# GpSimd waits for the coefficients of a chunk before its masks and decay products

### What is the reference?

```python
g = jnp.cumsum(blocks(g), axis=-1)
decay = jnp.exp(jnp.where(incl, g[..., :, None] - g[..., None, :], -jnp.inf))
k_beta = k * beta[..., None]
lmat = jnp.where(strict, jnp.einsum('bhnid,bhnjd->bhnij', k_beta, k) * decay, 0.0)
tmat = lax.linalg.triangular_solve(lmat + eye, jnp.broadcast_to(eye, lmat.shape), left_side=True, lower=True)
u = jnp.einsum('bhnij,bhnjv->bhniv', tmat, v * beta[..., None])
w = jnp.einsum('bhnij,bhnjd->bhnid', tmat, k_beta * jnp.exp(g)[..., None])
...
def step(s, xs):
    v_new = u_c - jnp.einsum('bhid,bhdv->bhiv', w_c, s)
    ...
    s = s * jnp.exp(g_last)[..., None, None] + jnp.einsum('bhid,bhiv->bhdv', k_dec, v_new)
```

### What was edited?

GpSimd, once it has computed `rs` of chunk c+2, waits for the mark "nle" of the same chunk, which VectorE sets when it has written the last of the three coefficients. Everything behind it on GpSimd (C5, gm_hi, gm_lo, Sd, C4) comes after that wait. No arithmetic is changed.

```diff
@@ -783,6 +783,7 @@
                 if live(c + 2):
                     DVE.wait(pool, c + 2, "sse")
                     POOL.done(pool.tensor_tensor(rs[:], sse[:], mhalf[:], ALU.pow), c + 2, "rs")
+                    DVE.wait(pool, c + 2, "nle")
                 if c == -2:
                     query_squares()
                 if live(c + 1):
```

### What did one profiled run look like?

The page is one execution under the profiler, slowest core; times in us unless marked ns, Lnnn a source line. Parts: engine busy times, 40 slices in busy tenths (PEclk is TensorE's granted clock), DMA queues, the critical chain, the costliest instruction groups (busy, mean ns, idle before and its releaser), DMA issues. The chain is left out here.

```text
span 1190.7 us, 15734 instructions; the slowest of 8 cores (1171.1 to 1190.7 us)
## 1 busy us (share of the span) xinstructions
PE 1068.5 (90%) x6312; PEld 927.4 (78%) x6312; DVE 525.0 (44%) x980; ACT 319.3 (27%) x780; POOL 183.1 (15%) x115
## 2 busy tenths in 40 slices
PE   5989999999999999999955888888988679999895
PEld 4758888888888888888854788787888658886895
DVE  5874124434333333334204677777666832221112
ACT  5631021211111111111013255445644522221001
POOL 3630000000000000000013444444311510000000
PEclk9989999999999999999988889998999789999998
DMA  7337333344434433423475644523111840000771
GB/s 217 125 104 207 92 91 91 103 123 109 132 110 131 98 91 91 129 91 95 121 187 113 180 87 93 138 52 73 39 36 44 186 163 1 1 1 1 253 282 41
DMA packets 75079, 128.74 MB, mean 108 GB/s; under 512 B 17632, under 2 KB 50336, under 8 KB 72704
## 3 DMA queue, kind: packets, MB, share of 16 engines
q1 hardware_dynamic: 63392, 114.56, 35.9%
q10 hardware_dynamic: 11616, 13.19, 3.1%
HBM read 110.97 MB, written 15.55 MB: 106 GB/s over the span
## 5 line engine op out<-in xcount | busy, mean ns | idle before, releaser
L487 PE MATMUL proj_acc<-proj_hn_hi,proj_w_hi 128*128 128x512 f32 (+1 forms) x672 | 269.3, 401 | 19.7 <-DVE proj_w_lo L382 14.0
L487 PE MATMUL proj_acc<-proj_hn_lo,proj_w_hi 128*128 128x512 f32 (+1 forms) x672 | 266.5, 397 | 0.0
L487 PE MATMUL proj_acc<-proj_hn_hi,proj_w_lo 128*128 128x512 f32 (+1 forms) x672 | 266.3, 396 | 0.0
L382 DVE TENSOR_TENSOR proj_w_lo<-proj_w_raw,proj_w_hi 128x512 fp32r<-128x512 f32 (+1 forms) x84 | 70.8, 851 | 259.7 <-ACT proj_w_hi L327 259.6
L487 PEld LDWEIGHTS proj_acc<-proj_hn_hi,proj_w_hi 128*128 128x128 f32 (+1 forms) x672 | 126.0, 187 | 52.5 <-issue 15.9
L487 PEld LDWEIGHTS proj_acc<-proj_hn_hi,proj_w_lo 128*128 128x128 f32 (+1 forms) x672 | 126.0, 187 | 31.4 <-issue 1.1
L487 PEld LDWEIGHTS proj_acc<-proj_hn_lo,proj_w_hi 128*128 128x128 f32 (+1 forms) x672 | 126.2, 188 | 30.2 <-issue 0.8
L327 ACT CAST proj_w_hi<-proj_w_raw 128x512 fp32r<-128x512 f32 (+1 forms) x84 | 50.5, 610 | 281.8 <-PE proj_acc L487 218.3
L531 PE MATMUL proj_acc<-proj_hn_own,proj_w_raw 128*128 128x147 f32 (+1 forms) x832 | 108.3, 289 | 1.2 <-DMA proj_w_raw<-in_w_tiles 1.2
L531 PEld LDWEIGHTS proj_acc<-proj_hn_own,proj_w_raw 128*128 128x128 f32 x832 | 107.1, 189 | 2.8 <-issue 1.4
L310 POOL COPY proj_tails<-proj_region 128x3 f32<-128x3 f32 x24 | 4.5, 187 | 506.6 <-DVE proj_region L415 506.6
(11 more groups left out here) (269 smaller groups left out, 1584.5 us busy)
## 6 DMA issues: line engine op xcount, KB each, us to landing
proj_w_raw<-in_w_tiles SPq DMA_DIRECT2D x96, 512.0 KB, 8.5
mixo_ring<-in_w_out_tiles SPq DMA_DIRECT2D x14, 1024.0 KB, 7.2
proj_region<-in_xT SPq DMA_DIRECT2D x16, 512.0 KB, 4.8
gdn_Lrep<-scratch_blocks SPq DMA_DIRECT2D x16, 512.0 KB
scratch_k<-proj_act_out ACTq DMA_DIRECT2D x8, 512.0 KB, 8.3
scratch_v<-proj_act_out ACTq DMA_DIRECT2D x8, 512.0 KB, 8.3
gdn_kv<-scratch_k SPq DMA_DIRECT2D x8, 512.0 KB, 6.6
gdn_kv<-scratch_v SPq DMA_DIRECT2D x8, 512.0 KB, 7.9
```

Source lines behind the costliest of these rows:

```text
L382: DVE.done(dve.tensor_tensor(w_lo[:, i % SPLIT, :, 0:n], raw_quarter(t, q)[:, :, 0:n], w_hi[:, i % SPLIT, :, 0:n].bitcast(F32), ALU.subtract),
L487: last = pe.matmul(acc_of(t, c)[0:n, :], w[:, i, k % QK, 0:n], h[:, k, cut(c)], start=(k == 0 and j == 0), stop=(k == KT - 1 and j == 2))
```

### What were the times without the change?

| | |
|---|---|
| time before, two runs | 1200.7 and 1243.04 us, median 1221.87 us |
| the profiled execution, its own time | 1192.46 us |
| its span, slowest core (6) | 1190.7 us |
| spans of the 8 cores | 1171.1 to 1190.7 us |
| TensorE matmul busy, over the span | 1068.5 us (90%) |
| VectorE / ScalarE / GpSimd busy | 525.0 / 319.3 / 183.1 us |
| the stretch of the delta rule (612 to 905 us) by slots: the slot at 752 to 782 us | 30 us, PE busy 24.81, VectorE 22.60, GpSimd 13.12 |

### Did it help?

The edit saved 1.6% of the run time.

The changed kernel took 1177.57 us (median of 11 executions, 1169.34 to 1247.83) against 1196.31 us for the kernel before (10 executions). The ratio is 0.984, with a 95% interval of 0.980 to 0.988: 19 us, or 1.6%, faster. The profiled executions went from 1192.46 to 1177.97 us, their slowest cores from 1190.7 to 1176.2 us.

A forecast was written before the change was run, and what follows sets the result against it. The prediction took a chain of waits between VectorE, ScalarE and TensorE to bound the delta rule's slots; removing 16.3 us of TensorE waits from 1192.5 us gave 1176 us, about 1184 us on the timed scale; forecast 1183 us, range 1169 to 1208.

The forecast's parts named there:

- VectorE is held off while GpSimd works on SBUF: Delta rule slots: kb, nlam and nle cost 5.9 us beside GpSimd's work; alone about 0.17 us each, 0.6 us with gaps.
- the 5.3 us by which the state comes earlier in each slot: New state some 5.3 us earlier; only TensorE's 3.46 us wait was at stake, its next operand being ready 2.8 us before it started.
- the gain is the wait itself, 16.3 us: TensorE's waits for the state's PSUM banks, 16.3 us in 5 slots, vanish and are the whole gain.
- the sum: 1192.5 - 16.3 = 1176 us against the profiled execution, about 1184 us against the faster of two timed runs.
- GpSimd's later masks cost nothing: GpSimd starts its masks 0.6 us later in a slot, and nobody waits for them there.
- the lower products and the new state would not be held up under GpSimd's reads: They overlap GpSimd's work but read PSUM; an add reading PSUM took its usual 0.69 us under mask C4.
- the case against: Lower products held off as kb was: the 5.3 us come back, later masks add 0.6 us in 8 slots, about 1205 us.
- the change lets VectorE's small work run alone: After rs, kb, nlam and nle run without GpSimd beside them, about 0.17 us each, 0.6 us with their gaps.
- The level: Point forecast of 1183 us, on the scale of the timed runs; about 1184 us against the faster of two.

### Why the prediction held, and where it was off

The main cause is shown: VectorE's three small coefficients of a chunk (kb, nlam and nle, 128x8 elements each) stood still while GpSimd read SBUF for its mask C5 and its decay products. They took 2.30, 1.82 and 1.82 us and take 0.17 each once GpSimd waits for them. So the new state comes earlier, and TensorE, which had waited 16.3 us in five slots for the PSUM banks that the state frees, no longer waits for them at all. With the wait kept and two more GpSimd products that read SBUF put ahead of it, kb and nlam took 2.31 and 2.29 us again and the ratio to the kernel before was 0.999; with fills of the same 4.7 us in their place, which read nothing, the coefficients took 0.17 us and the kernel 1175.55 and 1179.58 us in two executions. The Trainium skill, SBUF — State Buffer, section "Who interferes with whom", states that a VectorE instruction with two SBUF inputs contends with a GpSimd instruction that reads SBUF, and not with one that only writes it. By that rule kb, nlam and nle are held by products and not by fills; the traces agree, 2.3 against 0.17 us.

- That VectorE is held off while GpSimd works on SBUF: right for GpSimd's products, too wide for its writes. The fills write SBUF for 4.7 us, and kb, nlam and nle ran beside them in 0.17 us.
- That the 5.3 us by which the state comes earlier in each slot are worth only what TensorE waited: right as to where the slot's limit then lies. TensorE's first products of the solve moved from 8.85 to 5.3 us after the end of `rs`, no further, as the products ahead of them on TensorE end only then, and their operand is a copy of what those made. Moving the wait behind the mask C5, so that kb still takes 2.3 us, still took 12.6 of the 15.5 us of that core's wait away.
- That the gain is the wait itself, 16.3 us: incomplete. That the five slots became 16.2 us shorter in the mean of the cores is luck, for the sum had no term for the clock. In the kernel before, 29 of the 41 waits for the state on the eight cores were followed by slowed products. The 16 products behind the wait took up to 3.76 us in place of 2.02, at a granted clock of 0.54 in the window that was read. TensorE's work from there to the next products that use a copied operand took 7.65 to 9.25 us in place of 6.30, which came to 6.7 us a core. In the changed kernel cores 3, 4, 6 and 7 show nothing of it, and cores 2 and 5 0.3 us. With two more GpSimd products ahead of the wait for nle, which brought the waits for the state back, 36 of 48 were followed by slowed products; with the wait for nle put behind the mask, which left waits for the state of 0.2 to 1.5 us, none of 33 was.
- What took from the gain: on cores 0 and 1 the granted clock of 0.83, and on the others a longer wait elsewhere. TensorE's waits for R, a tile that VectorE writes for the products with the solved system, grew from 3.1 to 7.9 us on cores 4 to 7. There the wait for the state, 15.8 us, and the slowed products, 7.4 us, less the 4.9 us for R, make 18.3 us, and the five slots became 18.8 us shorter. What made the waits for R longer wasn't tried.
- That GpSimd's later masks cost nothing: right. They start 0.7 us later, and even with 4.7 us of fills ahead of them TensorE waited for none of them.
- That the lower products and the new state would not be held up under GpSimd's reads: right, and with it fell the case against, that they would be held as kb was, for 1205 us. The lower products take a median of 341 ns, beside 335 before. They have one input in PSUM and one in SBUF, beside a scalar of each partition, nlam, that lies in SBUF too; the same section of the Trainium skill states that a VectorE instruction with at most one SBUF input, outside its 2-port modes, doesn't contend with GpSimd, and the trace agrees with its 341 ns.
- That the change lets VectorE's small work run alone: incomplete. It named kb, nlam and nle only. In slots 4 and 5 VectorE writes two more small tiles behind nle, sqc and sq2, and sq2 now meets the mask C5: it went from 0.167 to 2.33 us. It costs nothing in the changed kernel, for in both slots the products of the solve still start without a wait for the state. It is no slack to build on: with two more GpSimd products ahead of the wait, the wait for the state was 4.7 and 4.1 us in those slots and 2.5 us or less in the others.
- The size: the sum counted 16.3 us, 1.4%; measured were 19 us, 1.6%. In the mean of the profiled cores 2.8 us lie outside the five slots: 1.5 in the two slots that fill the pipeline, 1.0 behind the last `rs` and 0.3 ahead of the first, and no run isolated these. In the filling slots the start-to-start times of single cores range over 29.1 to 36.4 us before and 28.3 to 35.1 after, so they may be scatter of their loads.
- The level: 1183 us was set from the faster of two timed executions, 1200.7 us. The kernel before has a median of 1196.31 in ten, so the start was some 4 us too high, and with the gain undersized by 2.4 us the time of 1177.57 lies 5 us under the point, inside the range of 1169 to 1208.

### What carries over to other kernels?

An instruction of a few elements that lasts about as long as its neighbour on GpSimd, as kb did with 2.30 us beside 2.35, may not be slow but held. Look for it in the durations, not in the idle times: here it showed as busy time, with min and median far apart (166 and 1818 ns for nle). A wait of 0.7 us on the engine that has slack, put so that the short dependent chain goes first, then buys what the long chain behind it waited for. Read that wait, not the durations saved, and read beside it how long TensorE's products take behind the wait: here 3.63 us instead of 2.02. Check every further small instruction behind the mark that is waited for.

### What did the runs show of the hardware beyond that?

The hold follows what a GpSimd instruction does, not merely that it lasts. GpSimd's power `rs` reads two SBUF tiles and takes 2.90 us, and VectorE's products with two SBUF inputs run through it unhindered. Changed kernel, core 4:

```profile
736.15 0.22 DVE L975 TENSOR_TENSOR gdn_prod<-gdn_Lrep,gdn_x 128x64 f32<-128x64 f32 x1 [0.81 <-DMA gdn_Lrep<-scratch_blocks]
...
737.22 0.24 DVE L975 TENSOR_TENSOR gdn_prod<-gdn_Lrep,gdn_x 128x80 f32<-128x80 f32 x1
...
737.90 2.90 POOL L785 TENSOR_TENSOR gdn_rs<-gdn_sse,gdn_mhalf 128x16 f32<-128x16 f32 x1 [12.86 <-DVE gdn_sse L935]
...
738.35 0.26 DVE L975 TENSOR_TENSOR gdn_prod<-gdn_Lrep,gdn_x 128x96 f32<-128x96 f32 x1
...
739.55 0.27 DVE L975 TENSOR_TENSOR gdn_prod<-gdn_Lrep,gdn_x 128x112 f32<-128x112 f32 x1
```

Ahead of `rs` 64 and 80 elements take 0.22 and 0.24 us, beside it 96 and 112 take 0.26 and 0.27: one slope, and nothing is held. The Trainium skill, SBUF — State Buffer, section "SBUF: two separate sides", states that whichever of the two starts first gets the shared ports for the whole instruction; for the masks that agrees, for this power of 16 elements the measurement differs, and why wasn't tried.

A fill does hold another kind of instruction. Tile gdn_sqc (sq2 is called gdn_sq here), in the changed kernel and then in the one with the fills (min/median/max ns):

```profile
L945 DVE TENSOR_SCALAR gdn_sqc<-gdn_rs x2: 165/165/165, 811.7 to 839.1; 128x8 f32<-128x8 f32 x2
L947 DVE SCALAR_TENSOR_TENSOR gdn_sq<-gdn_sqc x2: 2331/2334/2336, 811.9 to 839.3; 128x8 f32<-128x8 f32 x2
```

```profile
L951 DVE TENSOR_SCALAR gdn_sqc<-gdn_rs x2: 1254/1255/1256, 812.4 to 840.2; 128x8 f32<-128x8 f32 x2
L953 DVE SCALAR_TENSOR_TENSOR gdn_sq<-gdn_sqc x2: 168/168/168, 813.7 to 841.5; 128x8 f32<-128x8 f32 x2
```

sqc, a multiplication by a constant with one SBUF input, took 165 ns alone and 1255 ns beside a fill: started at 812.38 us, it ended at 813.63, when the first fill, of 1.81 us, ended. kb, with two SBUF inputs, took 166 ns beside the same fill. The Trainium skill, SBUF — State Buffer, section "Who interferes with whom", states that `tensor_scalar` can enter a 2-port mode and then contends with GpSimd; the 1255 ns agree.

Cores 0 and 1 of the profiled execution had a lower granted clock in the delta rule than the others. The windows of core 1 and core 4 of the changed kernel, 690 to 815 us (busy us of PE, PEld, DVE, ACT, POOL with instruction counts, then granted clock, DMA share, GB/s):

```profile
690.00:815.00 125.00, 120.48 (x944) 115.42 (x943) 77.30 (x258) 69.06 (x241) 58.55 (x27) 0.83 0.40 95
```

```profile
690.00:815.00 125.00, 114.96 (x1069) 109.78 (x1067) 81.34 (x262) 70.84 (x249) 60.32 (x28) 1.00 0.42 103
```

At 0.83 core 1 was busier and did less. From first to last `rs` it took 209.2 us and core 4 196.5 us; in the kernel before, with 0.96 and 0.94 in the same window, they took 218.4 and 220.7. So in this one execution core 1, which sets the time, gained 9 us in the stretch and others up to 24. What lowered the clock there wasn't tried.
